# A decoder layer step on one core: V page numbers read anew, p_own turned through the T banks, and LayerNorm steps moved half a tile

## The chip, the cores and the metric

One Trainium2 chip, of which the kernel uses one core. The metric is the device time of one execution in microseconds (us); lower is better. TensorE is called PE here, VectorE DVE, ScalarE ACT, GpSimd POOL, and SyncE SP.

## What is computed

One inference step of one hybrid decoder layer, all in float32: a prompt of 512 tokens and 32 sample tokens (8 sequences of 4), width 1024.

```python
h = rms_norm(x, g_pre)
z = h @ w_in                     # q | k | v | ga | u | vs | gg, 3072 columns
att = attend(q, k, v)            # 8 query heads, 4 kv heads, head size 64
u = gelu(u); v = group_layer_norm(gelu(vs), g_sgu)
gm = u * (tril(w_spatial) @ v + b_spatial)   # chunks of 128 positions
mix = concat(att * silu(ga), gm * silu(gg))
y = x + rms_norm(mix @ w_out, g_post)
```

The prompt attends to itself (block-sparse causal; with 512 tokens all its blocks are kept). The sample sequences attend to 1024 past positions each, that is 8 pages of 128 positions, found through page_table: each query scores the four past blocks of 256 keys by their mean key, keeps the best three, and adds its own 4 new positions. So for each of the 8 sequences 8 K pages and 8 V pages are gathered by numbers that are data. Besides y, the new K and V rows and the normalised v rows of the sample are outputs.

## The kernel before

**One written-out order.** schedule() (lines 82 to 150) makes one list of steps, and each engine's program walks that list, doing its own part of each step. The big work is the input projection: 24 column tiles of 128, each in two halves of tokens (256 and 288), so 48 halves, which are ("Z", tile, half) in the list. A half is 24 float32 matmuls on PE (lines 1387 to 1391), in three products of high and low parts. side[h] holds the steps that stand behind half h, in the order of the calls of after(); steps given by an earlier call come first. So the order of the calls is the order of the work within a half.

**Steps around the change.** The sample's attention runs in two rounds r of four sequences. DSC makes scores on PE, DSM the choice of blocks and the maximum on DVE, DEX the exponentials on ACT (8 over pd, one over p_own, the probabilities of the new positions; lines 866 to 875). DPT turns them on PE: pd in two halves through the two T banks, of which ACT takes the first and DVE the second into pdT (lines 876 to 883, 1143 to 1148, 1439 to 1448). p_own is turned into a free part of O[0], and ACT copies it to p_ownT; the semaphores own_turned and p_own_turned guard both. DPV multiplies page pg of round r by the probabilities (lines 1449 to 1470). DOD divides, DOT turns the result and DVE copies it by heads into att_s, in four copies (lines 1157 to 1168). VSN (one for each token tile tt, 4 is the sample's) turns v_s on PE, and DVE sums it, subtracts the mean into vn in one instruction (line 1176), ACT squares, and DVE sums the squares (lines 1169 to 1179, 884 to 892). LN takes the square roots on ACT (894 to 896) and the reciprocals on DVE, and LNM multiplies by them. PSC, PN, PTR, PPV and ATT are the prompt's attention, units u = 0 to 15, one for each half from 30 on: scores, exponentials and normalisation, turn, product with V, result.

**T banks.** Two banks T[0] and T[1] are used in turn by all steps that turn something. T_FREED_BY (lines 156 to 162) lists for each use which engine frees it; bank_free(eng, n) waits until use n-2 has been freed. An engine works strictly in order, so a use that is freed late by ACT or DVE stops PE.

**ACT's tables.** GELU (u and v_s tiles), the exponentials (with them tanh) and the square root need different tables; a table load is put ahead of the first function of another table. Copies and squares need none.

**SP's queue.** SP issues all loads. pages(b, part) (lines 567 to 571) reads four page numbers of the table, which lies in SBUF, into registers of SP. load_k(m) reads the four numbers of its pages, keeps them in page_ids[m], and issues four DMAs of 128 KB into one of four slots (573 to 581). load_v(m), page m of 16, which is page pg of round r for all four sequences, takes four of the kept registers and issues four DMAs (583 to 592). load_w(m) issues 1 MB, the weights of tiles 2m and 2m+1. Each has a key, the half at which it is meant to go, and SP works through the list sorted by these keys (lines 609 to 630), strictly in order: each waits until its slot is free, for load_v m >= 4 until DPV m-4 is done. From half 10.5 the order is: load_k 8, 9, load_w 5, load_k 10, 11, load_v 0, 1, load_k 12, load_w 6, load_v 2, load_k 13, 14, load_v 3, load_k 15, load_w 7, load_v 4 to 7, load_w 8, load_v 8 to 11, load_w 9, load_v 12, 13, load_w 10, load_v 14, 15.

load_v 4 and 5 are waited for by DPV(0, 4) and DPV(0, 5) behind half 24, load_v 6 and 7 by those behind half 25. load_w m is waited for by ACT's split of tile 2m, which is done at half 0 of tile 2m-1 (line 807).

Of the kernel before, what the change touches and what calls it, by code (L numbers as in the profile page):

```python
# [81 lines left out]
def schedule():  # L82
# [24 lines left out]
    after(28, ("DEX", 1))  # L107
    for n, h in enumerate((24, 25, 28, 29)):
        after(h, ("VSN", n))
    after(25, ("DSC", 6), ("DSC", 7), ("DPV", 0, 6), ("DPV", 0, 7))  # L110
    after(26, ("DOD", 0), ("DSM", 1))
    after(28, ("DOT", 0))
    after(30, ("DPT", 1))
    for pg in range(8):
        after(31 + pg // 2, ("DPV", 1, pg))
    after(31, ("VSN", 4))
    after(32, ("LN",))
    for n, tt in enumerate((4, 0, 1, 2, 3)):
        after(33 + 2 * n, ("LNM", tt))
# [37 lines left out]
for _s in SCHEDULE:  # L157
    _by = {"WT": ["act", "act"], "WB": ["dve"], "KVN": ["act"],
           "DPT": ["act", "dve"], "DOT": ["dve"], "VSN": ["dve"], "PTR": ["dve", "dve"],
           "SP": ["dve"], "SPS": ["dve"]}.get(_s[0], [])  # L160
    T_OF[_s] = len(T_FREED_BY)
    T_FREED_BY.extend(_by)
# [69 lines left out]
def build(nc, x_prompt, x_sample, cache_k, cache_v, page_table, g_pre, w_in, g_sgu, w_spatial,  # L232
# [13 lines left out]
    with ExitStack() as ctx:  # L246
# [193 lines left out]
        own_turned, p_own_turned = sem("own_turned"), sem("p_own_turned")  # L440
# [103 lines left out]
        def _(sp):  # L544
# [28 lines left out]
            def load_k(m):  # L573

                ids = page_ids[m] = pages(m // 2, m % 2)
# [7 lines left out]
            def load_v(m):  # L583
# [5 lines left out]
                for b in range(4):  # L589
                    at = page_ids[2 * (4 * r + b) + pg // 4][pg % 4]  # L590
# [8 lines left out]
            page_ids = {}  # L599
# [9 lines left out]
            queue = []  # L609
# [141 lines left out]
        def _(act):  # L751
# [32 lines left out]
            for s in SCHEDULE:  # L784
# [81 lines left out]
                elif kind == "DEX":  # L866
                    r = s[1]
                    act.wait_ge(d_bias, r + 1)
                    if r:
                        act.wait_ge(t_full, T_OF["DPT", r - 1] + 2)  # L870
                        act.wait_ge(own_turned, r)
# [4 lines left out]
                elif kind == "DPT":  # L876
                    r, n = s[1], T_OF[s]
                    if r:
                        act.wait_ge(dpv, PAGES * r)
                    take(n, pdT[:, :, 0:4, :].rearrange("p x j (c q) -> p (j c) x q", q=8), T[n % 2][:, :].rearrange("p (n x q) -> p n x q", x=4, q=8))  # L880
                    act.wait_ge(own_turned, r + 1)
                    nc.scalar.activation(p_ownT[:, :].rearrange("p (b c q) -> p b c q", b=4, c=KVH),
                                         O[0][0:SMP, 256:256 + P].rearrange("p (c b q) -> p b c q", c=KVH, b=4), ACT.Copy).then_inc(p_own_turned, 1)
# [87 lines left out]
        def _(dve):  # L971
# [26 lines left out]
            for s in SCHEDULE:  # L998
# [158 lines left out]
                elif kind == "DOT":  # L1157
                    r, n = s[1], T_OF[s]
                    dve.wait_ge(t_full, n + 1)
                    for odd in range(2):  # L1160
                        at = odd * DEC_T * 2
                        heads = T[n % 2][odd * HD:(odd + 1) * HD, at:at + 2 * 144].rearrange("p (c x) -> p c x", c=2)[:, :, 0:P] \
                            .rearrange("p c (b k t g) -> p c b k t g", b=4, k=KVH, t=DEC_T)
                        for g in range(2):
                            ins = nc.vector.tensor_copy(att_s[g * HD:(g + 1) * HD, :, 16 * r:16 * r + 16].rearrange("p (c o) (b t) -> p o c b t", o=2, t=DEC_T)[:, odd],
                                                        heads[:, :, :, 0, :, g])
                            ins.then_inc(t_free["dve"] if odd and g else dve_chain, 1)
                    chain[0] += 3
                elif kind == "VSN":
# [4 lines left out]
                    link(nc.vector.tensor_reduce(ln_mu[0:R, 0, :], src, AX.X, ALU.add))  # L1174
                    vt = vn[0:R, tt, :].rearrange("p (g c) -> p g c", g=GRP)
                    nc.vector.scalar_tensor_tensor(vt, ln_mu[0:R, 0, :].unsqueeze(2).broadcast_to([R, GRP, GCH]), -1.0 / GCH, src,  # L1176
                                                   ALU.mult, ALU.add).then_inc(t_free["dve"], 1)
# [126 lines left out]
        def _(pe):  # L1304
# [45 lines left out]
            for s in SCHEDULE:  # L1350
# [88 lines left out]
                elif kind == "DPT":  # L1439
# [7 lines left out]
                    pe.wait_ge(own_taken, 1)  # L1447
                    nc.tensor.transpose(O[0][0:SMP, 256:256 + P], p_own[:, :], ident[:, :]).then_inc(own_turned, 1)
                elif kind == "DPV":
# [14 lines left out]
                    if pg == PAGES - 1:  # L1464

                        pe.wait_ge(p_own_turned, r + 1)
                        by, count = freed(T_FREED_BY, T_OF["KVN", 4])
                        pe.wait_ge(t_free[by], count)
# [145 lines left out]
```

## Time and profile before

| | us |
|---|---|
| median of 3 runs | 289.63 |
| lowest and highest of them | 286.58, 289.71 |
| the profiled execution's own time | 289.71 |
| its span on the core | 288.0 |
| its granted TensorE clock, mean | 0.997 |

The span runs from the first to the last record of the profiled execution; 1.7 us of its own time lie outside. Times in rows are us from the span's start.

### The profile page before, as it was taken

What the parts mean: (1) busy time and instruction counts of PE and PEld (TensorE: products, weight loads), DVE (VectorE), ACT (ScalarE), POOL (GpSimd) and SP (SyncE); (2) the same over time, 40 slices, a digit from 0 to 9 for tenths busy, and PEclk for the clock granted to TensorE, in tenths of its full rate; (3) what the DMA queues carried; (4) which work ended last, traced back from release to release, by engine and by line L of the source; (5) the groups of instructions that cost most, each with busy time, mean ns of one, the idle gap of its engine ahead of it and who ended that gap; (6) DMA issues with size and microseconds to landing.
All of it is one profiled execution on the core that took longest, in us unless ns stands there. A gap on an engine that the chain in (4) does not pass through costs nothing.

```text
span 288.0 us, 6070 instructions
## 1 busy us (share of the span) xinstructions
PE 277.6 (96%) x2139; PEld 239.9 (83%) x2140; DVE 197.1 (68%) x447; ACT 155.0 (54%) x353; POOL 69.8 (24%) x85
## 2 busy tenths in 40 slices
PE   8999999999999999999898999999999999999992
PEld 2698999898998988899786899998898976867881
DVE  0675886499936354746449788889989895827763
ACT  5475458642677131268786456556563662718511
POOL 4256402400121022331132353351531510000000
PEclk9999999999999999999999999999999999999998
DMA  6957795429999895913337009004006604040043
GB/s 223 325 163 202 239 266 139 148 76 274 236 300 264 266 346 134 339 43 114 119 98 234 2 0 230 28 7 143 0 2 221 237 1 148 0 147 2 18 179 112
DMA packets 37602, 43.39 MB, mean 151 GB/s; under 512 B 2963, under 2 KB 32659, under 8 KB 37572
## 3 DMA queue, kind: packets, MB, share of 16 engines
q1 hardware_dynamic: 36626, 40.25, 45.9%
q0 software_dynamic: 944, 2.75, 3.6%
q8 instruction: 17, 0.28, 0.4%
q14 instruction: 13, 0.11, 0.1%
q10 hardware_dynamic: 2, 0.00, 0.0%
HBM read 39.59 MB, written 3.41 MB: 149 GB/s over the span
## 4 chain that ended last, share of the span: by engine, by line
PE 74%; DVE 13%; ACT 8%; issue 4%; DVEq 0%; POOL 0%; ACTq 0%; POOLq 0%
PE Z L1388 12%; PE Z L1389 11%; PE Z L1390 11%; PE T L1309 4%; DVE probs L1207 3%; PE S L1427 3%; PE O L1525 2%; DVE pT_lo L1213 2%; PE Z L1345 2%; ACT probs L908 2%; PE O L1462 2%; PE Z L1314 2%; PE S L1345 2%; PE Z L1347 2%; PE S L1346 2%
## 5 line engine op out<-in xcount | busy, mean ns | idle before, releaser
L1388 PE MATMUL Z<-act_hi,w_hi 128*128 128x256 f32 (+1 forms) x352 | 104.0, 295 | 0.6 <-ACT zvs L841 0.3
L1389 PE MATMUL Z<-act_lo,w_hi 128*128 128x256 f32 (+1 forms) x352 | 101.6, 289 | 0.0
L1390 PE MATMUL Z<-act_hi,w_lo 128*128 128x256 f32 (+1 forms) x352 | 101.2, 287 | 0.0
L1388 PEld LDWEIGHTS Z<-act_hi,w_hi 128*128 128x128 f32 x352 | 66.3, 188 | 2.9 <-issue 2.0
L1389 PEld LDWEIGHTS Z<-act_lo,w_hi 128*128 128x128 f32 x352 | 66.3, 188 | 0.0
L1390 PEld LDWEIGHTS Z<-act_hi,w_lo 128*128 128x128 f32 x352 | 66.2, 188 | 0.0
L680 POOL TENSOR_TENSOR w_lo<-w_raw,w_hi 128x1024 fp32r<-128x1024 f32 x16 | 38.3, 2391 | 69.8 <-ACT w_hi L766 69.8
L766 ACT ACTIVATE w_hi<-w_raw 128x1024 fp32r<-128x1024 f32 x32 | 33.5, 1050 | 15.0 <-DMA w_raw<-in_w_out 9.9
L982 DVE TENSOR_TENSOR w_lo<-w_raw,w_hi 128x1024 fp32r<-128x1024 f32 x16 | 19.3, 1211 | 16.0 <-ACT w_hi L766 15.9
L908 ACT ACTIVATE probs<-S,nmax 128x128 f32<-128x128 f32 (+3 forms) x32 | 16.6, 524 | 23.1 <-DVE nmax L1197 15.7
L1084 DVE STREAM_TRANSPOSE kT<-k_ring 128x1024 f32<-128x1024 f32 x16 | 19.7, 1238 | 0.6 <-PE S L1427 0.5
L1207 DVE TENSOR_SCALAR probs<-probs,rsum 128x128 f32<-128x128 f32 (+3 forms) x32 | 15.6, 487 | 1.1
L1197 DVE TENSOR_REDUCE nmax<-S 128x1 f32<-128x128 f32 (+3 forms) x32 | 14.2, 482 | 1.0 <-PE S L1501 0.9
L1213 DVE TENSOR_TENSOR pT_lo<-T,pT_hi 128x128 fp32r<-128x128 f32 (+3 forms) x32 | 14.1, 482 | 0.4 <-ACT pT_hi L920 0.4
L1501 PE MATMUL S<-k_lo,q_st 128*128 128x256 f32 (+2 forms) x32 | 12.9, 405 | 0.0
L920 ACT ACTIVATE pT_hi<-T 128x128 fp32r<-128x128 f32 (+3 forms) x32 | 12.2, 440 | 0.3 <-PE T L1309 0.3
L1309 PE MATMUL T<-ident,probs 128*128 128x128 f32 x80 | 11.6, 273 | 0.7 <-DVE vn L1176 0.7
L850 ACT ACTIVATE th<-Z 128x256 f32<-128x256 f32 (+1 forms) x16 | 6.4, 400 | 10.6 <-PE Z L1390 10.4
L738 POOL TENSOR_TENSOR vn<-vn,g_sgu_bc 128x512 f32<-128x512 f32 (+1 forms) x5 | 6.4, 1281 | 23.1 <-DVE vn L1189 23.1
L1525 PE MATMUL O<-pT_hi,v_st 128*128 128x256 f32 x40 | 10.5, 290 | 1.2 <-DVE zga L1227 0.8
L1204 DVE RECIPROCAL rsum<-psums 128x1 f32<-128x1 f32 x32 | 5.2, 161 | 8.8 <-ACT probs L908 8.8
L1499 PE MATMUL S<-k_hi,q_st 128*128 128x256 f32 (+2 forms) x32 | 11.1, 347 | 0.0
(253 smaller groups left out, 537.1 us busy)
## 6 DMA issues: line engine op xcount, KB each, us to landing
w_raw<-in_w_in SPq DMA_DIRECT2D x11, 1024.0 KB, 6.6
k_ring<-in_cache_k SPq DMA_DIRECT2D x64, 128.0 KB, 2.9
v_ring<-in_cache_v SPq DMA_DIRECT2D x64, 128.0 KB, 4.2
w_raw<-in_w_out SPq DMA_DIRECT2D x8, 512.0 KB, 4.3
x_sb<-in_x_prompt SPq DMA_DIRECT2D x4, 512.0 KB, 6.5
x_res<-in_x_prompt SPq DMA_DIRECT2D x4, 512.0 KB, 5.6
out<-y_sb SPq DMA_DIRECT2D x8, 256.0 KB, 2.0
w_raw<-in_w_in SPq DMA_DIRECT2D x2, 512.0 KB, 8.2
```

What stands on the lines that cost most here:

```text
L680: nc.gpsimd.tensor_tensor(w_split_tile(False, n), w_tile(n), w_split_tile(True, n).bitcast(fp32), ALU.subtract)\
L766: nc.scalar.activation(w_split_tile(True, n), w_tile(n), ACT.Copy).then_inc(w_hi_done, 1)
L908: ins = nc.scalar.activation(probs[:, u % 2, g, 0:keys], S[:, g * 512:g * 512 + keys], ACT.Exp, bias=nmax[:, u % 2, g:g + 1], accum_out=ps ...
L982: nc.vector.tensor_tensor(w_split_tile(False, n), w_tile(n), w_split_tile(True, n).bitcast(fp32), ALU.subtract)\
L1084: nc.vector.transpose(kT[:, m // 2 % 2, m % 2, :, :, :].rearrange("p q a j -> p (q a j)"), k_slot(m).rearrange("p q c -> p (q c)")).then_i ...
L1207: nc.vector.tensor_scalar(part, part, rsum[:, u % 2, g:g + 1], 0.5, ALU.mult, ALU.mult).then_inc(p_norm, 1)
L1213: nc.vector.tensor_tensor(pT_lo[:, u % 2, 0:blocks, g, :], T[(n + g) % 2][:, 0:blocks * P].rearrange("p (j q) -> p j q", q=P), pT_hi[:, u ...
L1309: return nc.tensor.transpose(T[n % 2][0:out_rows, col:col + rows], in_, ident[0:rows, 0:rows])
L1388: mm(out, wh[:, k, :], act_hi[:, k, cols], start=(k == 0), stop=False)
L1389: mm(out, wh[:, k, :], act_lo[:, k, cols], start=False, stop=False)
L1390: last = mm(out, wl[:, k, :], act_hi[:, k, cols], start=False, stop=(k == KD - 1))
L1525: last = mm(O[o_bank(u)][:, 0:256], v_st[:, j, kvh, :], part[:, u % 2, j, :, :].rearrange("p g q -> p (g q)"), start=(j == 0 and e == 0), ...
```

## The change

- The own-position probabilities p_own are turned in DPT into a T bank, as its third use, freed by ACT. own_turned and p_own_turned go, with the waits on them; the last DPV of a round waits for the freeing of that third use instead.
- load_k keeps no page numbers. Four new entries find_v in SP's queue, with keys 11.7, 18.9, 23.2 and 28.9, read the V pages' numbers by 4 calls of pages each, and load_v uses these.
- DEX 1 stands behind VSN 2 and DOT 0 of half 28 in place of ahead of them. VSN 4 moves from half 31 to half 30, ahead of DPT 1. LN moves from half 32 to 31 and stands ahead of DPV there; LNM moves from 33, 35, ... to 32, 34, ...
- DOT's copies are eight, one for each head, in place of four.
- VSN makes the mean by an instruction of its own (tensor_scalar on 8 numbers a row) and then subtracts it.

```diff
-    after(28, ("DEX", 1))
-    for n, h in enumerate((24, 25, 28, 29)):
+    for n, h in enumerate((24, 25, 28, 29, 30)):
         after(h, ("VSN", n))
     after(25, ("DSC", 6), ("DSC", 7), ("DPV", 0, 6), ("DPV", 0, 7))
     after(26, ("DOD", 0), ("DSM", 1))
     after(28, ("DOT", 0))
+    after(28, ("DEX", 1))
     after(30, ("DPT", 1))
+    after(31, ("LN",))
+    for n, tt in enumerate((4, 0, 1, 2, 3)):
+        after(32 + 2 * n, ("LNM", tt))
     for pg in range(8):
         after(31 + pg // 2, ("DPV", 1, pg))
-    after(31, ("VSN", 4))
-    after(32, ("LN",))
-    for n, tt in enumerate((4, 0, 1, 2, 3)):
-        after(33 + 2 * n, ("LNM", tt))
...
-           "DPT": ["act", "dve"], "DOT": ["dve"], "VSN": ["dve"], "PTR": ["dve", "dve"],
+           "DPT": ["act", "dve", "act"], "DOT": ["dve"], "VSN": ["dve"], "PTR": ["dve", "dve"],
...
-                ids = page_ids[m] = pages(m // 2, m % 2)
+                ids = pages(m // 2, m % 2)
...
-                    at = page_ids[2 * (4 * r + b) + pg // 4][pg % 4]
+                    at = v_pages[m // 4][b][pg % 4]
...
-            queue = []
+            v_pages = {}
+
+            def find_v(m):
+
+                v_pages[m // 4] = [pages(4 * (m // PAGES) + b, m % PAGES // 4) for b in range(4)]
+
+            queue = [(at, find_v, m) for at, m in ((11.7, 0), (18.9, 4), (23.2, 8), (28.9, 12))]
...
                     if r:
-                        act.wait_ge(t_full, T_OF["DPT", r - 1] + 2)
-                        act.wait_ge(own_turned, r)
+                        act.wait_ge(t_full, T_OF["DPT", r - 1] + 3)
...
-                    act.wait_ge(own_turned, r + 1)
-                    nc.scalar.activation(p_ownT[:, :].rearrange("p (b c q) -> p b c q", b=4, c=KVH),
-                                         O[0][0:SMP, 256:256 + P].rearrange("p (c b q) -> p b c q", c=KVH, b=4), ACT.Copy).then_inc(p_own_turned, 1)
+                    take(n + 2, p_ownT[:, :].rearrange("p (b c q) -> p b c q", b=4, c=KVH), T[(n + 2) % 2][0:SMP, 0:P].rearrange("p (c b q) -> p b c q", c=KVH, b=4))
...
-                    for odd in range(2):
-                        at = odd * DEC_T * 2
-                        heads = T[n % 2][odd * HD:(odd + 1) * HD, at:at + 2 * 144].rearrange("p (c x) -> p c x", c=2)[:, :, 0:P] \
-                            .rearrange("p c (b k t g) -> p c b k t g", b=4, k=KVH, t=DEC_T)
-                        for g in range(2):
-                            ins = nc.vector.tensor_copy(att_s[g * HD:(g + 1) * HD, :, 16 * r:16 * r + 16].rearrange("p (c o) (b t) -> p o c b t", o=2, t=DEC_T)[:, odd],
-                                                        heads[:, :, :, 0, :, g])
-                            ins.then_inc(t_free["dve"] if odd and g else dve_chain, 1)
-                    chain[0] += 3
+                    for hd in range(HEADS):
+                        kvh, g = hd // 2, hd % 2
+                        frm = (kvh % 2) * HD
+                        src = T[n % 2][frm:frm + HD, (kvh // 2) * P:(kvh // 2 + 1) * P].rearrange("p (b k t g) -> p b k t g", b=4, k=KVH, t=DEC_T)[:, :, kvh, :, g]
+                        ins = nc.vector.tensor_copy(att_s[g * HD:(g + 1) * HD, kvh, 16 * r:16 * r + 16].rearrange("p (b t) -> p b t", t=DEC_T), src)
+                        ins.then_inc(t_free["dve"] if hd == HEADS - 1 else dve_chain, 1)
+                    chain[0] += HEADS - 1
...
+                    link(nc.vector.tensor_scalar(ln_mu[0:R, 1, :], ln_mu[0:R, 0, :], 1.0 / GCH, None, ALU.mult))
                     vt = vn[0:R, tt, :].rearrange("p (g c) -> p g c", g=GRP)
-                    nc.vector.scalar_tensor_tensor(vt, ln_mu[0:R, 0, :].unsqueeze(2).broadcast_to([R, GRP, GCH]), -1.0 / GCH, src,
-                                                   ALU.mult, ALU.add).then_inc(t_free["dve"], 1)
+                    nc.vector.tensor_tensor(vt, src, ln_mu[0:R, 1, :].unsqueeze(2).broadcast_to([R, GRP, GCH]), ALU.subtract).then_inc(t_free["dve"], 1)
...
-                    pe.wait_ge(own_taken, 1)
-                    nc.tensor.transpose(O[0][0:SMP, 256:256 + P], p_own[:, :], ident[:, :]).then_inc(own_turned, 1)
+                    bank_free(pe, n + 2)
+                    nc.tensor.transpose(T[(n + 2) % 2][0:SMP, 0:P], p_own[:, :], ident[:, :]).then_inc(t_full, 1)
...
-                        pe.wait_ge(p_own_turned, r + 1)
-                        by, count = freed(T_FREED_BY, T_OF["KVN", 4])
-                        pe.wait_ge(t_free[by], count)
+                        for use in (T_OF["DPT", r] + 2, T_OF["KVN", 4]):
+                            by, count = freed(T_FREED_BY, use)
+                            pe.wait_ge(t_free[by], count)
```

## Rows read from the trace of the kernel before

**Rows 1.** The page, busy time by engine (share, instructions).
```profile
PE 277.6 (96%) x2139; PEld 239.9 (83%) x2140; DVE 197.1 (68%) x447; ACT 155.0 (54%) x353; POOL 69.8 (24%) x85
```
**Rows 2.** The timeline of PE: start us, length us, operation, [idle before, releaser].
```profile
88.43 0.39 PE L1388 MATMUL Z<-act_hi,w_hi 128*128 128x256 f32 x1 [0.31 <-ACT zvs L841]
...
108.53 1.08 PE L1462 MATMUL O<-v_ring,pdT 128*32 128x258 f32 x16
...
133.24 1.29 PE L1309 MATMUL T<-ident,pd 128*128 128x128 f32 x8
134.37 0.27 PE L1448 MATMUL O<-ident,p_own 128*32 128x128 f32 x1
...
141.69 0.30 PE L1309 MATMUL T<-ident,probs 128*128 128x128 f32 x1 [0.74 <-DVE vn L1176]
...
154.16 0.36 PE L1525 MATMUL O<-pT_hi,v_st 128*128 128x256 f32 x1 [0.85 <-DVE zga L1227]
```
**Rows 3.** The timeline of SP's queue, DMA issues.
```profile
59.99 5.57 SPq L580 DMA_DIRECT2D k_ring<-in_cache_k  x8
...
67.60 5.69 SPq L580 DMA_DIRECT2D k_ring<-in_cache_k  x8
...
96.58 0.40 SPq L560 DMA_DIRECT2D w_raw<-in_w_in  x1
...
100.85 0.38 SPq L591 DMA_DIRECT2D v_ring<-in_cache_v  x1
```
**Rows 4.** The line of the page reads (L570) on SP, 66 to 68 us; ns min/median/max.
```profile
L570 SPq FUSED_REGOPS  x4: 147/150/152, 66.4 to 67.2; - x4
L570 SPq SEQ_ASSERT  x4: 18/18/18, 66.6 to 67.4; - x4
L570 SPq TENSOR_LOAD <-pages_i x1: 295/295/295, 66.1 to 66.1; - x1
```
**Rows 5.** The line of the K issues (L580) on SP, whole span.
```profile
L580 SPq FUSED_REGOPS  x64: 37/42/48, 15.6 to 96.0; - x64
...
L580 SPq DMA_DIRECT2D k_ring<-in_cache_k x64: 316/317/1197, 15.8 to 96.2; - x64
```
**Rows 6.** DMA issues at 97 to 99.3 and 99.6 to 101.3; last number us to landing.
```profile
v_ring<-in_cache_v SPq DMA_DIRECT2D x4, 128.0 KB, 5.1
...
v_ring<-in_cache_v SPq DMA_DIRECT2D x4, 128.0 KB, 4.3
```
**Rows 7.** Windows of 1 us: PE busy, granted clock, DMA share, GB/s.
```profile
282.00:283.00 1.00, 0.53 (x3) 1.00 0.00 0
...
286.00:287.00 1.00, 0.00 (x0) 0.65 1.04 385
```
**Rows 8.** The warm matmuls (L1314), at 0 to 9 and 13 to 14.3 us.
```profile
L1314 PE MATMUL Z<-warm x8: 606/631/631, 1.4 to 8.2; 128*128 128x512 bf16 x8
...
L1314 PE MATMUL Z<-warm x3: 379/379/380, 13.3 to 13.7; 128*128 128x512 bf16 x3
```
**Rows 9.** The timeline of ACT.
```profile
88.56 0.61 ACT L777 ACTIVATE pdT<-T 128x512 f32<-128x512 f32 x1
...
126.70 1.28 ACT L874 ACT_TABLE_LOAD   x1
...
130.22 0.68 ACT L892 ACTIVATE ln_sq<-vn 128x512 f32<-128x512 f32 x1
...
132.21 0.41 ACT L845 ACTIVATE zu<-Z 128x288 f32<-128x288 f32 x1
133.86 0.63 ACT L892 ACTIVATE ln_sq<-vn 128x512 f32<-128x512 f32 x1 [1.23 <-DVE vn L1176]
...
146.12 1.28 ACT L895 ACT_TABLE_LOAD   x1
```
**Rows 10.** A small tensor_scalar on DVE (L1060), of 4 numbers a row.
```profile
L1060 DVE TENSOR_SCALAR off<-ind x1: 170/170/170, 43.6 to 43.6; 128x4 f32<-128x4 f32 x1
```
**Rows 11.** The timeline of DVE.
```profile
131.54 0.84 DVE L1165 COPY q_s<-T 64x32 f32<-64x32 f32 x4
...
133.13 0.69 DVE L1176 SCALAR_TENSOR_TENSOR vn<-ln_mu,T 128x512 f32<-128x512 f32 x1
```

More of the change, by code:

```diff
@@ L439, in build @@
         dsc, down, own_taken = sem("dsc"), sem("down"), sem("own_taken")
-        own_turned, p_own_turned = sem("own_turned"), sem("p_own_turned")
         d_bias = sem("d_bias")
@@ L597, in load_first @@
                 sp.dma_start(dst, w_in_v[:, :, e * P:(e + 1) * P]).then_inc(w_first[e], 16)
-            page_ids = {}
             load_first(0)
@@ L1517, in _ @@
                         pe.wait_ge(own_taken, 1)
-                        pe.wait_ge(p_own_turned, 2)
                     for v in o_bank_before(u):
```

## The prediction, made before the change was run

> **What bounds the kernel now.** I read the page first, then PE's timeline, then SP's, ACT's and DVE's around the edits. The page says that TensorE (PE) is busy for 277.6 us of a span of 288.0 [rows 1]: of the 10.4 us that it is not, about 5.5 lie behind its last matmul, which ends near 282.5 [rows 7]. In the middle there is almost nothing to win: the two longest waits are 0.74 us at 141.7, where a probability turn needs the bank that VSN 4's subtraction on DVE still reads, and 0.85 us at 154.2 [rows 2]. So the question is not what the change saves, but whether it opens a hole in PE's work.
>
> The second thing to see is that SP, whose row looks idle as only DMA issues are drawn, has no rest where the change adds to it. From the issue at 59.99 to the one at 100.85 [rows 3] its 17 loads follow each other with gaps of 0.1 us, or of 1.5 to 2.0 us where a load_k reads four page numbers. No wait is left in this stretch: what is added in it moves all that follows.
>
> **The page reads on SP.** The change reads the V pages' numbers anew, 16 extra calls of pages(), four in each find_v. One call is a table read of 295 ns from 66.1 and four register operations and assertions, the last at 67.4 [rows 4]: 1.35 us. So a find_v takes 4 x 1.35 = 5.4 us. Their places in SP's queue, worked out from the keys: the first stands between load_k 9 and load_w 5, the second between load_k 15 and load_w 7, the third behind load_v 7, the fourth behind load_w 9. The first two fall in the full stretch: 10.8 us ahead of load_v 4 and 5. Also, a K issue carries an address operation of 42 ns [rows 5] that the V issues now lack, as they reuse K's registers; with new registers they need it: 24 issues up to load_v 5 at 0.04 us, 1.0 us. Together 11.8 us.
>
> How much room is there? Page 4's four issues take 5.1 us to land, page 5's 4.3, with the last of these at 100.85 [rows 3, 6]: pages 5 are there at about 105.2, pages 4 a microsecond earlier. PE starts on page 4 at 108.53 and on page 5 half a microsecond later [rows 2]: room 3.8 us for page 5, a little more for page 4. So PE is late by 11.8 - 3.8 = 8.0 us. From this I take 1.5 for transfers that land sooner when they are issued more thinly, estimated from the same rows (5.1 and 4.3 against 3 or so where the queue is thin): **6.5 us**. From below: were the calls to overlap down to their busy parts (0.295 + 4 x 0.165 = 0.96 us), 7.7 - 3.8 - 1.5 = 2.4 us. From above: at the whole 1.5 us from the read at 66.1 to the first issue behind it at 67.60 [rows 3, 4], eight calls are 12.0, and the loss 9.2 with nothing taken off. I take the value of the call's own rows. The weights that also slide (load_w 5, 6, 7) stay ahead of their use by my count: load_w 7 goes out at about 108 in place of 96.58 [rows 3], and its first user is half 26, behind the hole. The third and fourth find_v fall where SP waits today; load_w 8, which the third holds up by 5.4 us at most, is for half 30.
>
> The Trainium skill, "DMA: Bandwidth & Descriptors", section "Latency and other measured facts", gives a table read a floor of about 600 ns. This trace has 295 ns; by the page's figure the sum would be some 2.4 us more. The measured one decides.
>
> **The clock.** In this hole PE has nothing to do for about 6 us, DPV 4 and 5 at its end. The trace has one such idle time: PE ends at 282.5 with a granted clock of 1.00, and in 286 to 287 it is 0.65 on average, so it fell to half near 286.3 [rows 7]; 2.4 GHz becomes 1.2. At the kernel's start a warm matmul of 512 columns takes 606 to 631 ns, later 379 [rows 8], so work at the low level takes up to twice the time. How long it would stay low the trace doesn't show: at nothing the cost is 0, at the 12 us within which the slow start ends (1.4 to 13.3) it is 6. I take a third of the way between the ends, near 4 us at half speed: **1.9 us**. "TensorE: Matmul & The Clock Gate" of the Trainium skill, section "HAM oscillation", warns of just this: a wait for a DMA re-throttles the array and the next burst starts cold. By it this term is sure; by the rows it is likely.
>
> **The turn of p_own into a T bank.** It took a free part of O[0]; now it is the third user of two banks and waits for ACT to take the first half of pdT. In round 0 PE went on at 88.43, and ACT's take runs 88.56 to 89.17 [rows 2, 9]: 0.9 us late. That lies ahead of the hole, whose end is set by SP, so it costs nothing; without the hole it costs 0.9.
>
> In round 1 it meets the new order. I follow it on the old clock. VSN 2's square now precedes DEX 1 on ACT, so the exponentials with their load, 3.5 us (126.70 to 130.22), run 129.0 to 132.5 [rows 9]. Then a load of 1.28, the GELU of half 29 (0.4) and VSN 3's square end at 134.85, where before it was 134.49. DVE's sum for VSN 3 stands in front of VSN 4's steps: 134.9 to 135.55, then sum, new scaling (0.17 for one like it [rows 10], with its wait 0.2) and subtraction (0.69 each [rows 11]) until 137.2. But in the new schedule VSN 4 and DPT 1 follow half 30 at once: PE, through with it at 133.24, turns VSN 4 and the first half of pd until 134.2, and needs VSN 4's bank for the second: a wait of 3 us. Then ACT, in order, does VSN 4's square (0.63) and only then the take (0.6), to 138.4, and PE turns p_own to 138.7. There before it was at 134.4, with VSN 4's turn 134.8: 3.9 us lost. Given back: the waits of 0.74 and 0.85 us, covered by the delay. The table load of 1.28 us ahead of LN's square root [rows 9] follows GELU directly now, and one load in all goes; it is in the shadow of PE's matmuls and counted in these two. Net **2.3 us**, at least 0 (ACT and DVE are let go before PE by the first hole, but they depend on PE's halves again 15 us later), at most 4.5. A second drop of the clock in this wait may cost up to 2; I take 0.4.
>
> **Small operations on DVE.** DOT now has eight copies where four took 0.84 us [rows 11]; at 0.17 to 0.2 each that is 0.7 more, twice. The first is ahead of the VSN 3 sum, which waits for ACT anyway. The second, at 170.7, is ahead of a maximum that the scores wait for: 0.3, between 0 and 0.7. The scalings of VSN 0, 1 and 3 lie beside DVE's idle time. LNM and LN one half sooner move the same work.
>
> **Sum.** 6.5 + 1.9 + 2.3 + 0.4 + 0.3 = 11.4 us on the profiled execution's own 289.71 us (span 288.0 and 1.7 around it), which is the median of the runs shown (289.63) but for 0.1: **301 us**.
>
> **The rivals.**
> - No drop of the clock, since a few turns and V products break the idle time: the sum without 1.9 and 0.4, 299 us. For it: at the end of the trace the clock stayed whole for almost 4 us of idleness, and here page 4's products and a weight load may stand within the hole. Chance 0.20.
> - All larger: reads at 1.5 us each with nothing taken off (+2.7), clock low for longer (+2): 306 us. For it: v pages of a full queue land late. Chance 0.12.
> - Reads mostly hidden, by issues that today wait for the queue and then don't: 1 of 6.5 us is left, no clock term: 289.7 + 1 + 2.3 + 0.3 = 293.3. For it: a K issue takes 316 ns at least and 1197 at most [rows 5]; against: at the median of 317 few can be such. Chance 0.13.
> - Not slower: the missing table load and the early LN decide. If eight reads cost less than the room of 3.8 us (under 0.5 us each, were the engine to fetch them side by side) and VSN 4's bank is free before 134.2, only the gains of 0.74 and 0.85 stay: 288.3 us. Against: each call's assertions stand one behind another. Chance 0.08.
> - The change doesn't do what it says (the second read of the same table is merged with the first): as the one before with the turns' cost, 291 us. Chance 0.02.
>
> The forecast itself has 0.45, with a range of its own of 297 to 305. A measurement of this kernel can tell about 2% from no change, so 5.8 us. Slower by over 2% (above 295.4): nearly all of 0.45, 0.20 and 0.12, and a little of the fourth, 0.80; within 2%: 0.18; faster: 0.02. Range 293 to 308.
>
> **What would show it.** Right: 32 table reads in SP's row; load_v 4 issued near 109 and landed near 115; PE idle in front of DPV(0,4) by some 5 to 6 us, released by a DMA; the granted clock at half behind it; a wait in front of DPT 1's second half of about 3 us on DVE's VSN 4 subtraction, and one of about 1 us on ACT; one table load fewer on ACT. Wrong: v_ring never named as what PE waits for, reads well under 1.3 us, or PE's busy time and end unchanged. Above 308, a weight load came late, or the low clock lasted.

## The result and the profile after

The changed kernel takes **309.17 us** (median of 4 runs, 308.66 to 310.04) beside 289.50 for the one before (4 runs, 286.58 to 289.71): a ratio of 1.071 (1.064 to 1.078), slower. The prediction was 301.0 with a range of 293 to 308. The profiled execution took 307.59 us, with a span of 305.9.

The times of one kernel fall into two groups some 2.7 us apart (of 29 runs of before 10 lie at 286.05 to 287.65 and 19 at 289.11 to 290.32), and a run over 1.5% above the fastest of its kernel is left out of the figures below. A difference arises ahead of half 2: before's profiled execution begins it at 23.87, after's at 21.24, the others here between 20.27 and 23.94. So places are compared by the start of each Z half, counted from the start of half 2 in the same execution.

```
start of half, us after half 2's     before    after   later by
20   behind DPT 0                     64.56    65.40      0.84
25   behind DPV(0,4), DPV(0,5)        86.08    97.43     11.35
26                                    93.25   105.31     12.06
30                                   106.43   118.47     12.04
31   behind DPT 1                    111.34   130.00     18.66
34                                   131.42   149.03     17.61
36                                   143.51   161.10     17.59
37   behind LNM and DOT 1            148.19   168.00     19.81
41                                   168.39   188.32     19.93
42   behind an LNM                   173.90   194.61     20.71
47                                   202.23   222.76     20.53
```

So 20.53 us are lost, in four places: 0.84 at DPT 0, 11.2 around DPV(0,4), 5.6 around DPT 1 (6.6, of which 1.0 is won back by half 34), and 2.9 behind halves 36 and 41. From the page of after: the busy times, PE's row, the clock's, and the engines' shares of the chain that ended last:

```profile
PE 280.4 (92%) x2140; PEld 242.1 (79%) x2140; DVE 206.7 (68%) x460; ACT 154.0 (50%) x352; POOL 69.8 (23%) x85
...
PE   8999999999989908997599997999999999999992
...
PEclk9799999999999966999699999999999999999999
...
PE 50%; DVE 21%; SPq 13%; issue 8%; ACT 5%; DMA 2%; DVEq 0%; POOL 0%; ACTq 0%; POOLq 0%
```

PE was busy for 277.6 us [rows 1] and is now for 280.4, although it does the same work; the rest of the 20 is idleness. The 0 in PE's row shows where the largest piece lies, and the clock is at 6 tenths in that slice and the next. The clock's other 6 stands below the 5 in PE's row. SP's queue has 13% of the chain; before, it had no share in it. The waits of PE, from the view of waits (line, what for, us in total, times, longest):

```profile
PE O L1460 <- DMA v_ring<-in_cache_v: 9.0, 2, 8.6
PE T L1307 <- DVE vn L1175: 4.8, 1, 4.8
PE T L1307 <- DVE q_s L1164: 2.0, 1, 2.0
PE Z L1312 <- POOL warm L657: 1.4, 1, 1.4
PE T L1446 <- ACT pdT L780: 1.2, 1, 1.2
```

The fourth is as before, and no wait names a load of weights. The waits of 0.74 and 0.85 us [rows 2] are gone.

**The reads.** SP's queue after, where before it had the issues of [rows 3]:

```profile
57.32 5.56 SPq L578 DMA_DIRECT2D k_ring<-in_cache_k  x8
68.34 0.40 SPq L558 DMA_DIRECT2D w_raw<-in_w_in  x1
...
98.70 1.85 SPq L578 DMA_DIRECT2D k_ring<-in_cache_k  x4
106.37 0.41 SPq L558 DMA_DIRECT2D w_raw<-in_w_in  x1
106.97 9.13 SPq L589 DMA_DIRECT2D v_ring<-in_cache_v  x16
```

The two find_v are the gaps: 62.88 to 68.34, 5.46 us, and 100.55 to 106.37, 5.8 us with the work between two loads. The read itself, all over the span, beside [rows 4]:

```profile
L568 SPq FUSED_REGOPS  x128: 147/147/178, 13.7 to 142.3; - x128
L568 SPq SEQ_ASSERT  x128: 18/18/28, 14.0 to 142.5; - x128
L568 SPq TENSOR_LOAD <-pages_i x32: 293/300/496, 13.2 to 141.2; - x32
```

There are 32 table reads, with a median of 300 ns. load_w 7 goes out at 106.37 where it went at 96.58, and with the 2.63 us by which after's execution reached half 2 earlier that is a slide of 12.4. PE's timeline at the hole, and the DMA issues of the window 107 to 109 (the last number is us to landing, as in [rows 6]):

```profile
115.39 1.09 PE L1460 MATMUL O<-v_ring,pdT 128*32 128x258 f32 x8 [8.62 <-DMA v_ring<-in_cache_v]
116.89 1.09 PE L1460 MATMUL O<-v_ring,pdT 128*32 128x258 f32 x8 [0.41 <-DMA v_ring<-in_cache_v]
```
```profile
v_ring<-in_cache_v SPq DMA_DIRECT2D x4, 128.0 KB, 5.7
g_sgu_bc<-in_g_sgu POOLq DMA_DIRECT2D x1, 256.0 KB, 7.0
```

Those four belong to page 4; page 5's four have a median of 5.7 too. Before, the two groups had 5.1 and 4.3 us [rows 6]: with PE waiting for them, the pages landed later, not sooner. PE needs the last issue of a page: page 4's took 6.7 us (from 108.63) where it had taken 5.1 (from 98.95). A POOL load of 256 KB now runs beside them; before it was issued at 109.58, when pages 4 and 5 had landed. That it costs the difference was not tried. The other traces bear it out in part: page 5's four issues take 5.2 to 6.5 us in the six kernels in which this load goes out beside them, and 2.7 to 5.7 in the eight in which it goes later, but page 4's last issue took 6.6 in a_reads_early and 7.1 in b_own_T without it.

**The clock.** Windows of after. Behind the window and its length stand the busy us of PE, PEld, DVE, ACT and POOL, then the granted clock, the DMA share and GB/s:

```profile
108.00:110.00 2.00, 0.00 (x0) 0.00 (x0) 0.00 (x0) 0.00 (x0) 0.29 (x1) 1.00 0.99 343
110.00:111.00 1.00, 0.00 (x0) 0.00 (x0) 0.00 (x0) 0.00 (x0) 0.00 (x0) 0.51 1.09 368
...
116.00:120.00 4.00, 3.59 (x25) 2.30 (x18) 0.87 (x3) 0.00 (x0) 0.00 (x0) 0.50 0.64 205
120.00:122.00 2.00, 2.00 (x16) 2.00 (x16) 1.30 (x2) 0.63 (x1) 0.00 (x0) 0.94 0.00 0
...
147.00:148.00 1.00, 0.00 (x0) 0.00 (x0) 0.97 (x2) 0.00 (x0) 0.73 (x1) 0.78 0.00 0
148.00:154.00 6.00, 5.45 (x23) 4.87 (x24) 3.14 (x9) 4.17 (x9) 0.00 (x0) 0.50 0.02 4
```

PE stopped at 106.8. The clock was whole until 110, then 0.5, that is 1.2 GHz, until past 120: so the products of pages 4 and 5 ran at the low level, and each took 638 ns where it took 381. The clock falls again in the shorter wait at DPT 1.

**DPT 1.** DVE's timeline, where [rows 11] had one fused subtraction of 0.69, and POOL's:

```profile
145.01 0.67 DVE L1172 TENSOR_REDUCE ln_mu<-T 32x8 f32<-32x512 f32 x1
145.71 2.04 DVE L1173 TENSOR_SCALAR ln_mu<-ln_mu 32x8 f32<-32x8 f32 x1
147.79 0.68 DVE L1175 TENSOR_TENSOR vn<-T,ln_mu 32x512 f32<-32x512 f32 x1
...
184.96 2.46 DVE L1187 TENSOR_TENSOR vn<-vn,ln_rstd 128x512 f32<-128x512 f32 x1
187.34 1.59 DVE L1164 COPY q_s<-T 64x16 f32<-64x16 f32 x8
```
```profile
145.40 2.34 POOL L683 TENSOR_TENSOR w_lo<-w_raw,w_hi 128x1024 fp32r<-128x1024 f32 x1 [8.70 <-ACT w_hi L769]
...
184.49 2.38 POOL L683 TENSOR_TENSOR w_lo<-w_raw,w_hi 128x1024 fp32r<-128x1024 f32 x1 [6.87 <-ACT w_hi L769]
```

A scaling of 8 numbers a row took 2.04 us where one like it took 0.17 [rows 10]. It began 0.3 us after POOL's subtraction for the weight split of tile 16 and ended with it (147.75 and 147.74). The same pattern stands at 184.96: LNM, 0.68 us before, took 2.46 beside a later split of POOL's. So in two of PE's waits (4.84 and 2.00 us) there is a part that POOL caused, and the view of waits names DVE alone.

### The profile page after: what moved, and what is told of

The parts are those of the page before. It is cut to its first block, busy times and chain, and to the rows that moved or that the text cites. A ratio compares the mean times of both kernels' runs of the same rounds, so it can differ in the third digit from the quotient of the medians.

```text
span 305.9 us, 6291 instructions
## 1 busy us (share of the span) xinstructions
PE 280.4 (92%) x2140; PEld 242.1 (79%) x2140; DVE 206.7 (68%) x460; ACT 154.0 (50%) x352; POOL 69.8 (23%) x85
## 4 chain that ended last, share of the span: by engine, by line
PE 50%; DVE 21%; SPq 13%; issue 8%; ACT 5%; DMA 2%; DVEq 0%; POOL 0%; ACTq 0%; POOLq 0%
PE Z L1386 6%; PE Z L1387 5%; PE Z L1388 5%; SPq L568 5%; SPq L578 5%; DVE probs L1205 4%; SPq L589 3%; DVE pT_lo L1211 3%; DVE vn L1187 3%; PE T L1307 2%; ACT probs L908 2%; PE Z L1343 2%; DMA v_ring<-in_cache_v 2%; DVE O L1220 2%; PE S L1343 2%
## 5 line engine op out<-in xcount | busy, mean ns | idle before, releaser
L1386 PEld LDWEIGHTS Z<-act_hi,w_hi 128*128 128x128 f32 x352 | 67.4, 192 | 2.3 <-issue 2.0
L1387 PEld LDWEIGHTS Z<-act_lo,w_hi 128*128 128x128 f32 x352 | 67.3, 191 | 0.0
L1388 PEld LDWEIGHTS Z<-act_hi,w_lo 128*128 128x128 f32 x352 | 67.1, 191 | 0.0
L1460 PE MATMUL O<-v_ring,pdT 128*32 128x258 f32 x128 | 9.7, 417 | 9.0 <-DMA v_ring<-in_cache_v 9.0
L1205 DVE TENSOR_SCALAR probs<-probs,rsum 128x128 f32<-128x128 f32 (+3 forms) x32 | 16.4, 512 | 1.1
L1172 DVE TENSOR_REDUCE ln_mu<-T 128x8 f32<-128x512 f32 (+1 forms) x5 | 3.4, 688 | 18.4 <-PE T L1307 18.4
L1460 PEld LDWEIGHTS O<-v_ring,pdT 128*32 128x32 f32 x128 | 3.5, 113 | 12.5 <-DMA v_ring<-in_cache_v 10.1
L892 ACT ACTIVATE ln_sq<-vn 128x512 f32<-128x512 f32 (+1 forms) x5 | 3.1, 629 | 19.8 <-DVE vn L1175 19.8
```

Of the source, the lines that this page charges most:

```text
L1205: nc.vector.tensor_scalar(part, part, rsum[:, u % 2, g:g + 1], 0.5, ALU.mult, ALU.mult).then_inc(p_norm, 1)
L1386: mm(out, wh[:, k, :], act_hi[:, k, cols], start=(k == 0), stop=False)
L1387: mm(out, wh[:, k, :], act_lo[:, k, cols], start=False, stop=False)
L1388: last = mm(out, wl[:, k, :], act_hi[:, k, cols], start=False, stop=(k == KD - 1))
```

## The experiments

Kernels whose names begin with a are after with one edit undone or changed, those with b are before with one part of the change or a new edit. "Aligned" is the lateness of half 47 against before by the table's measure; after has +20.53. It comes from one profiled execution of each kernel. Ahead of their edits the kernels agree within 0.05 us, but for steps of 0.1 in b_reads_fill, 0.2 in b_sched and 0.8 in a_lnm_odd, all behind half 7.

**a_reads_kept**: after, but the K pages' numbers are kept for V as before, and no find_v.

```diff
-                ids = pages(m // 2, m % 2)
+                ids = page_ids[m] = pages(m // 2, m % 2)
-                    at = v_pages[m // 4][b][pg % 4]
+                    at = page_ids[2 * (4 * r + b) + pg // 4][pg % 4]
-            queue = [(at, find_v, m) for at, m in ((11.7, 0), (18.9, 4), (23.2, 8), (28.9, 12))]
+            queue = []
```

> The kernel after, but load_v takes the kept page numbers of load_k again (no find_v). Theory 1 (the 8 us wait for V pages is SP's issue time: 8 calls of pages() of 1.35 us, plus address operations): the wait in front of DPV(0,4) is gone, with the low clock behind it; PE reaches the next half of the projection 11.3 us sooner, so the time is about 309.2 - 11.3 = 297.9 us. Rival (the V pages land late because the transfer queue is crowded by the weight load just ahead of them, which stays): a wait of some 5 us is left, about 303 us or more.

Measured: 296.84 us (295.05 to 299.45) beside 289.65, ratio 1.029 (1.022 to 1.036); aligned +8.84, that is 11.69 less than after. No wait for v_ring is left; those of 4.8, 2.0 and 1.2 us stay as they were. The reads cost 11.7 us, the largest part by far, and the rest is independent of them.

**b_reads**: before with the find_v alone (the first four queue places of the change, nothing else).

> The kernel before, with the page reads of the change alone (find_v at its keys, nothing else). Theory 1 (these reads by themselves make the hole in front of DPV(0,4)): taking them out of the kernel after moved all halves from 25 on by 11.7 us; here DPT 0's turn costs nothing ahead of the hole, so the hole is 0.9 us longer: 289.6 + 12.5 = 302.1 us. Rival (the hole needs the shifted turns and steps as well): under 296 us.

Measured: 299.49 (298.80 to 301.26, 3 runs) beside 289.15, ratio 1.038 (1.029 to 1.048); aligned +11.66. It is the same size from the other side, but 0.8 less than expected: of the 0.9 by which the hole was to be longer without DPT 0's delay, 0.55 shows (11.77 from half 20 to 26, in after 11.22). The wait for v_ring is 9.4 us, longest 8.8.

**a_reads_early**: after with the first two find_v moved ahead in SP's queue.

```diff
-            queue = [(at, find_v, m) for at, m in ((11.7, 0), (18.9, 4), (23.2, 8), (28.9, 12))]
+            queue = [(at, find_v, m) for at, m in ((8.2, 0), (8.3, 4), (23.2, 8), (28.9, 12))]
```

> The kernel after, with the first two find_v (keys 11.7 and 18.9) moved to keys 8.2 and 8.3, where SP waits for 8.4 us (51.6 to 60.0 in the trace of before) in front of load_k 8. The same 16 calls, the same DMAs. Theory 1, in the form that only the place of the reads costs: 10.9 us of reads begin at about 49, end near 60, 2.5 us later than load_k 8 goes today; the V pages lose at most 2.5 us of their room of 3.8: no wait in front of DPV(0,4), 298 to 299 us. Rival (the new registers or the reads themselves cost wherever they stand, or the queue is crowded): the wait stays over 5 us, over 303 us.

Measured: 303.57 (302.81 to 304.43, 3 runs), ratio 1.055 (1.047 to 1.063); aligned +13.28, 7.25 less than after. PE still waits for v_ring:

```profile
PE O L1460 <- DMA v_ring<-in_cache_v: 2.3, 2, 1.6
```

I had expected the reads to be hidden nearly whole in SP's wait for a K slot ahead of load_k 8. They stand behind load_w 4, issued at 51.02, which itself waits for the split of its tile; 10.9 us of reads don't fit into the rest of the wait, and load_k 8, issued at 64.00 in an execution whose half 2 begins at 23.70, is 4.2 us late (before 59.99 and 23.87). The clock fell here too, to 0.50 from 112 to 114. So the place of a read on SP decides most of its price, but this place is not free.

**b_reads_fill**: b_reads with 72 matmuls more on PE in the hole.

```diff
+                    if (r, pg) == (0, 4):
+                        for f in range(72):
+                            mm(O[0][:, 0:256], w_split_tile(True, 12)[:, f % KD, :], act_hi[:, f % KD, 0:256], start=True, stop=True)
                     pe.wait_ge(v_in[m % 4], 64 * (m // 4 + 1))
```

> As b_reads, but PE fills most of the hole with 72 matmuls of 256 columns (8.5 us at full clock) into a part of O[0] that nothing reads, ahead of its wait for page 4. They are extra work that the output does not use. The transfers are the same, so what differs is the clock. Theory 1 with a clock term: the granted clock stays 1.00, and DPV 4 and 5, VSN 0's turn and half 25 run at their usual length: 1.5 to 2 us less than b_reads, 300.3 us. Rival (the clock costs nothing, as the work behind the hole is bound by the second page's transfer): the same as b_reads within 0.5 us; or the filler runs over the hole, and the time is more.

Measured: 298.38 (297.05 to 300.47), ratio 1.038 (1.030 to 1.046); aligned +10.61, 1.05 less than b_reads. Its windows and PE's timeline (the filler ends at 114.31):

```profile
110.00:114.00 4.00, 4.00 (x36) 4.00 (x35) 0.00 (x0) 0.00 (x0) 0.00 (x0) 1.00 0.88 261
114.00:116.00 2.00, 0.95 (x11) 0.27 (x9) 0.00 (x0) 0.00 (x0) 0.00 (x0) 1.00 1.06 359
116.00:120.00 4.00, 3.58 (x31) 3.17 (x32) 1.58 (x3) 0.63 (x1) 0.00 (x0) 1.00 0.48 151
```
```profile
114.98 0.64 PE L1470 MATMUL O<-v_ring,pdT 128*32 128x258 f32 x8 [0.67 <-DMA v_ring<-in_cache_v]
116.42 0.64 PE L1470 MATMUL O<-v_ring,pdT 128*32 128x258 f32 x8 [0.79 <-DMA v_ring<-in_cache_v]
```

The clock stays whole and the hole stays: its end is the landing (PE still waits 0.67 us behind the filler). Counted from DPV(0,4) to half 26, b_reads takes 11.05 us and this kernel 9.60 (before 8.59): the low clock costs 1.45 us there. Of that 0.4 is not won by half 47, since page 4 landed later by as much in this execution. The other 1.0 us is page 5, which PE can't take right behind page 4.

**b_own_T**: before with p_own turned into a T bank, its third use (and the waits that go with it).

```diff
-           "DPT": ["act", "dve"], "DOT": ["dve"], "VSN": ["dve"], "PTR": ["dve", "dve"],
+           "DPT": ["act", "dve", "act"], "DOT": ["dve"], "VSN": ["dve"], "PTR": ["dve", "dve"],
-                    pe.wait_ge(own_taken, 1)
-                    nc.tensor.transpose(O[0][0:SMP, 256:256 + P], p_own[:, :], ident[:, :]).then_inc(own_turned, 1)
+                    bank_free(pe, n + 2)
+                    nc.tensor.transpose(T[(n + 2) % 2][0:SMP, 0:P], p_own[:, :], ident[:, :]).then_inc(t_full, 1)
```

> The kernel before, with p_own turned into a T bank as DPT's third use, nothing else. Theory (the prediction's): 0.9 us in round 0, as in all traces so far; in round 1, in the old order, ACT takes the first half of pd at 135.6 to 136.2 and PE comes at 134.4: 1.8 us, of which the later waits of 0.74 and 0.85 us give back most: 289.6 + 0.9 + 0.4 = 290.9 us. Rival (the shifted parity of all later T bank uses costs or gains by itself): more than 1 us away from that.

Measured: 292.00 (290.56 to 292.46), ratio 1.012 (1.005 to 1.020), too small to settle by 2%; aligned +2.70: 0.9 at DPT 0 and 1.9 at DPT 1. The view of waits has 2.9 us for ACT's pdT in two waits, the longest 1.7. The waits of 0.74 and 0.85 us stay, which I had expected to give back most of the delay at DPT 1; they go by the new order, not by this delay.

**b_sched**: before with the change's order alone (DEX 1, VSN 4, LN and LNM moved).

> The kernel before, with the schedule of the change alone (DEX 1 behind VSN 2 and DOT 0; VSN 4, LN and LNM half a tile sooner); VSN fused, DOT by four copies, p_own by O[0], kept page numbers. Theory 2 (DPT 1's second half waits for VSN 4's subtraction, 2.5 us without the small operation): of it 1.4 us come back as the two old waits go. Theory 3: LNM on POOL's splits adds 1.8 to 2.2. Together 289.6 + 1.1 + 2.0 + up to 1 for a low clock = 292.7 to 293.7 us. Rival (the loss of round 1 comes from the third T use, not from the order): at most 2 us over before, 291.5.

Measured: 291.87 (290.38 to 292.15, 5 runs), ratio 1.013 (1.006 to 1.020), too small to settle by 2%; aligned +2.89, of which 0.22 stood there ahead of half 30. The pieces, each against before: +2.94 from half 30 to 31, -1.35 to 32 and -1.09 from 33 to 34 (the two old waits and their followers, given back), +1.47 from 36 to 37 and +0.81 from 41 to 42.

```profile
PE T L1308 <- DVE vn L1175: 2.6, 1, 2.6
PE Z L1313 <- POOL warm L653: 1.4, 1, 1.4
PE T L1308 <- DVE q_s L1164: 1.3, 1, 1.3
```

So the order alone gives back almost all that it costs at DPT 1, and its net loss is at LNM: the place where the prediction had nothing. Behind its wait of 2.6 us at DPT 1 (132.25 to 134.80) the clock stayed whole:

```profile
134.00:135.00 1.00, 0.20 (x2) 0.20 (x3) 0.71 (x2) 0.22 (x1) 1.00 (x1) 1.00 0.00 0
135.00:137.00 2.00, 2.00 (x18) 1.90 (x17) 1.56 (x4) 1.06 (x4) 1.10 (x1) 1.00 0.00 0
```

**a_vsn_fused**: after with the mean subtracted in one instruction as before, no tensor_scalar.

```diff
-                    link(nc.vector.tensor_scalar(ln_mu[0:R, 1, :], ln_mu[0:R, 0, :], 1.0 / GCH, None, ALU.mult))
-                    nc.vector.tensor_tensor(vt, src, ln_mu[0:R, 1, :].unsqueeze(2).broadcast_to([R, GRP, GCH]), ALU.subtract).then_inc(t_free["dve"], 1)
+                    nc.vector.scalar_tensor_tensor(vt, ln_mu[0:R, 0, :].unsqueeze(2).broadcast_to([R, GRP, GCH]), -1.0 / GCH, src,
+                                                   ALU.mult, ALU.add).then_inc(t_free["dve"], 1)
```

> The kernel after, with VSN's mean subtracted by the one fused instruction of before (no small tensor_scalar). Theory 2 (in VSN 4 that small operation on 8 numbers took 2.04 us and not 0.17, as it waited for POOL's weight split from 145.4 to 147.7): PE's wait in front of DPT 1's second half falls from 4.84 to 2.8 us, and the clock may not fall there: 1.9 us or, with the clock, 3 us less, 306 to 307.3 us. Rival (the 2 us are a wait for ACT's square that the trace puts on the wrong instruction): the wait stays over 4.5 us, and the time within 0.3 us of 309.

Measured: 307.62 (304.87 to 308.01), ratio 1.060 (1.054 to 1.066); aligned +18.26. From half 30 on it wins 2.81 us on after (at half 30 it was 0.54 later, as its hole happened to be longer). PE's wait fell from 4.8 to 2.5, but another of 0.48 for ACT's pdT followed it, and the clock fell here all the same, for about 3 us of work in place of 6:

```profile
152.00:154.00 2.00, 2.00 (x9) 2.00 (x10) 0.46 (x2) 1.95 (x5) 0.00 (x0) 0.50 0.01 4
```

The 2.81 us hold both the scaling and this shorter stretch. The subtraction that is left reads one operand from the T bank and ran beside POOL's split, unhindered:

```profile
148.73 0.68 DVE L1174 SCALAR_TENSOR_TENSOR vn<-ln_mu,T 32x512 f32<-32x512 f32 x1
```
```profile
148.41 2.35 POOL L683 TENSOR_TENSOR w_lo<-w_raw,w_hi 128x1024 fp32r<-128x1024 f32 x1 [8.48 <-ACT w_hi L769]
```

**a_split16_dve**: after with the low part of tile 16's weights made on DVE, so that POOL is idle beside VSN 4.

```diff
-    return "pool" if n in (0, 1, 5, 6) or 13 <= n <= NT else "dve"
+    return "pool" if n in (0, 1, 5, 6) or 13 <= n <= NT and n != 16 else "dve"
```

> The kernel after, with the weight split of tile 16 on DVE in place of POOL, so that POOL is idle while VSN 4 runs. Theory 2 (the small operation of VSN 4 waits for POOL): it takes 0.17 us as its four sisters. DVE has 1.2 us of split more in that place, so PE's wait of 4.84 us falls only to 4.0 to 4.3, and the time is 308 to 309. Rival (the operation is slow for its 32 rows or its place in the order): it stays near 2 us and the wait grows to 6.

Measured: 309.53 (308.76 to 310.35) beside 289.27, ratio 1.075 (1.068 to 1.082); aligned +20.07, 0.46 less than after. DVE's timeline:

```profile
147.90 1.22 DVE L982 TENSOR_TENSOR w_lo<-w_raw,w_hi 128x1024 fp32r<-128x1024 f32 x1 [0.26 <-ACT w_hi L769]
149.04 0.67 DVE L1172 TENSOR_REDUCE ln_mu<-T 32x8 f32<-32x512 f32 x1
149.75 0.16 DVE L1173 TENSOR_SCALAR ln_mu<-ln_mu 32x8 f32<-32x8 f32 x1
```

With POOL idle, the very same scaling takes 0.16 us. Its 1.9 us were POOL's. The time is hardly better, as the split now stands in front on DVE for 1.22.

**a_lnm_odd**: after with LNM back at halves 33, 35, ...

```diff
-        after(32 + 2 * n, ("LNM", tt))
+        after(33 + 2 * n, ("LNM", tt))
```

> The kernel after, with LNM at halves 33, 35, 37, 39, 41 as before (LN stays at 31). Theory 3 (LNM at an even half falls on POOL's weight split, and takes 2.46 us and not 0.69 at 184.96 and 208.84): both are back at 0.69, PE's wait of 2.0 us for DOT 1's bank is gone, 2.2 us less, 307.0 us. Rival (DOT's eight copies, 1.59 us and not 0.84, make that wait): it stays at 1.5 us or more, about 308.7.

Measured: 306.84 (305.82 to 307.64), ratio 1.061 (1.058 to 1.065); aligned +19.71. At half 30 it was 1.64 us later than after, ahead of anything that the edit touches; from there on it wins 2.46 on after. The line of LNM, first here and then in after (ns min/median/max):

```profile
L1187 DVE TENSOR_TENSOR vn<-vn,ln_rstd x5: 672/684/686, 167.7 to 213.5; 128x512 f32<-128x512 f32 x4, 32x512 f32<-32x512 f32 x1
```
```profile
L1187 DVE TENSOR_TENSOR vn<-vn,ln_rstd x5: 670/2202/2459, 161.3 to 208.8; 128x512 f32<-128x512 f32 x4, 32x512 f32<-32x512 f32 x1
```

The wait for q_s fell from 2.0 to 0.4 us, with the same eight copies. From half 36 to 37 this kernel still loses 0.60 us against before, which leaves DOT's copies as its cause; the rest of the 2.22 that after loses there was LNM.

**b_as_odd, b_ln31, b_as_ln**: could the same reading help before? There AS, one multiplication of 128 columns behind half 40, took 2.06 us beside POOL's split. b_as_odd moves it behind half 41; b_ln31 moves LN to 31, as the change does; b_as_ln does both.

```diff
-    after(32, ("LN",))
+    after(31, ("LN",))
     for n, tt in enumerate((4, 0, 1, 2, 3)):
+        if tt == 3:
+            after(41, ("AS",))
         after(33 + 2 * n, ("LNM", tt))
-    after(40, ("AS",))
```

> The kernel before, with AS (one small multiplication on DVE, which at half 40 took 2.06 us beside POOL's weight split) moved to half 41, ahead of LNM 3. Theory 3 (such a DVE operation is held up by a running POOL operation): it takes under 0.3 us; in that stretch DVE is in the chain that ends last, so up to 1 us less, 288.5 us. Rival (the operation is slow for its layout): 2.0 us there too, no gain.

> The kernel before, with LN at half 31 in place of 32 (behind VSN 4, which stays). The square root's table load then follows GELU's and one load of 1.28 us goes. Theory: PSC 1's exponentials come 1.7 us later, PSC 2's 1.9 us sooner; the wait of 0.85 us before PPV 1 goes, and a new one of 0.3 to 0.5 us may come before PSC 2: 0 to 0.5 us less, 289.0 us. Rival (the load was hidden, and the delay of PSC 1 shows): up to 1 us more.

> Both of these edits on the kernel before. They touch stretches 45 us apart and should add: 0.5 to 1.5 us less than before, 288.0 to 289.0 us.

Measured, all beside the same 29 runs of before (289.27, 286.05 to 290.32), 12 runs each: b_as_odd 288.29, ratio 0.999 (0.995 to 1.003), aligned -1.14; b_ln31 286.44, ratio 0.996 (0.991 to 1.000), aligned -0.87; b_as_ln 287.96, ratio 0.997 (0.993 to 1.000), aligned -1.70. AS takes 0.28 us in b_as_odd, and the wait of 0.85 us is gone in b_ln31. By the aligned count both edits help, and together they give 1.70 of the 2.01 us of their sum. By the medians none is told from before, since the gains are smaller than the distance between the two groups and a median falls in one or the other.

## Why the prediction missed

It said slower, by the right first cause, and missed the size: 11.4 us foretold, 20.5 lost by the aligned count, 19.7 by the medians, which is above its range. Three steps failed: the 1.5 us taken off for transfers, the scaling at 0.17 us, and LNM at nothing. Step by step:

- **Eight reads on SP, 11.8 us of slide.** Right but for 0.6: 12.4. That they lie in a stretch without a wait, and that PE stops for v_ring, was right too, and so was the 1.35 us of a call. The Trainium skill's floor of about 600 ns for a table read ("DMA: Bandwidth & Descriptors", "Latency and other measured facts") is not what the 32 reads show: 293 to 496 ns, median 300.
- **"From this I take 1.5 for transfers that land sooner."** This step failed, in sign. The pages took 5.7 us where they had taken 5.1 and 4.3, and page 4's last issue 6.7 and not 5.1. PE came to page 4 9.5 us late (115.39 - 21.24 against 108.53 - 23.87), not 6.5: that issue slid by 12.3 us, its transfer took 1.6 longer, and 4.4 of this fell into the room that the page had before. Page 5 then cost 1.0 more. A stalled PE didn't thin the queue: load_w 7, a megabyte, still goes out right ahead of the pages, and the DMA share was 0.99.
- **The clock, 1.9 us.** Right in kind: it fell in the hole, and its price in b_reads is 1.45 where it falls and 1.05 at the end. "TensorE: Matmul & The Clock Gate", section "HAM oscillation", of the Trainium skill says that a wait for a DMA lets the array fall back and the next burst starts cold: the trace agrees, at 0.50 until past 120. The hole from DPT 0 to half 26 cost 12.06 in all against 8.4 foretold.
- **0.9 at DPT 0, swallowed by the hole.** Right: 0.84 there, and page 4 reached PE at nearly the same time without it (93.94 us behind half 2 in b_reads, 94.15 in after).
- **DPT 1, net 2.3 and 0.4 for the clock.** The wait on DVE's subtraction came as named, at 4.84 instead of 3. The term that was mis-sized is the new scaling, "0.17 for one like it": it took 2.04 beside POOL's weight split. b_own_T and b_sched, with the fused form, lose less; a_vsn_fused puts the price of the scaling, with what it adds at the low clock, at 2.81, and a_split16_dve shows POOL as its cause. The clock fell too, to 0.50 for the 6 us behind, where I had put 0.4 on a chance. From half 31 to 32 after loses 0.05 us and b_sched, at the whole clock, wins 1.35, which puts the price at 1.4. The waits of 0.74 and 0.85 us went as foretold, but by the order and not by the delay. The wait on ACT of about 1 us is not there: the turns before it took 1.12 us at the low clock, and ACT was done. Net 5.55 against 2.7. ACT has one table load fewer, as counted.
- **"LNM and LN one half sooner move the same work."** This step failed. LN's half is right (b_ln31 wins), but LNM's even halves are those at which POOL splits weights: 2.2 us at half 36 and 0.8 at 41, with DOT's 0.6 among them (0.3 foretold). The trace of before had shown what this costs, in two rows that I hadn't looked at: AS, and a normalisation of 128 columns.

```profile
190.94 2.06 DVE L1255 TENSOR_TENSOR zga<-zga,q_s 128x128 f32<-128x128 f32 x1
...
204.20 1.89 DVE L1207 TENSOR_SCALAR probs<-probs,rsum 128x128 f32<-128x128 f32 x1
...
206.19 0.29 DVE L1207 TENSOR_SCALAR probs<-probs,rsum 128x128 f32<-128x128 f32 x1
```

Those are rows of DVE's timeline before, beside POOL's splits of 190.46 and 203.60; the last is the same operation once POOL is done.

The differences add up: hole 12.06 instead of 8.4, DPT 1 5.55 instead of 2.7, LNM and DOT 2.94 instead of 0.3, together 9.1 on the 11.4. From the parts, b_own_T 2.70, b_sched 2.67 (without the 0.22 ahead of its edit), the scaling 2.81 and DOT 0.6 make 8.8 of the 8.84 of a_reads_kept, and the reads are the other 11.69. That sum is closer than it deserves, and this is luck: b_own_T has a wait on ACT at DPT 1 that after doesn't have, and neither it nor b_sched has the low clock. Of the rivals, "all larger" (306, 0.12) was nearest, and its reason, that pages of a full queue land late, is what came; its other terms did not, neither a read of 1.5 us nor a clock that stays low for longer. What stays open is why the pages landed later: POOL's load of g_sgu beside them is a candidate that was argued and not tried, and by the traces it isn't all of it.

## What to carry to other kernels

Before a step is moved, compare the maximum of its group with the median and look at what POOL does at the new place: a DVE operation on SBUF took 3.6 to 13 times its time beside a POOL operation here, and no view names the one as the other's releaser. Register reads on the engine that issues the loads are work like any other: count them, and place them only where that engine waits for longer than they take. An estimate that takes something off a loss needs a row that shows it.

## What the runs showed of the hardware

- DVE is held by a running POOL tensor_tensor from SBUF: a scaling of 8 columns 0.16 to 2.04 us, a multiplication of 512 columns 0.68 to 2.46, one of 128 columns 0.28 to 2.06. Each ended with POOL or at most 0.6 us behind it, and POOL kept its 2.34 to 2.47 us. An instruction with one operand in PSUM ran beside it in 0.68. The Trainium skill, "SBUF — State Buffer", section "Who interferes with whom", has this as an exclusive lock on a port pair: a tensor_scalar in a two-port mode or an instruction with two SBUF inputs is blocked for the whole of a GpSimd instruction that began first. The trace agrees in each of these cases, the free one too; in which mode the scaling ran, no row shows.
- A wait of 8.6 us on PE, and one of 4.8, took the granted clock to 0.50; in the first it was still whole from 108 to 110, with PE idle since 106.8. The price was 1.45 us for the first kind (b_reads against b_reads_fill) and about 1.4 for the second (after against b_sched), much less than the idleness. Of two waits of 2.5 and 2.6 us at DPT 1, the one in a_vsn_fused, with 0.48 more behind it, was followed by a clock of 0.50, and the one in b_sched was not. In a_reads_early waits of 1.55 and 0.79 us, with only page 4's products between them, were followed by 0.50 too.
- Four register operations and assertions around a table read cost SP more than the read itself: 0.66 us of a call's 1.35, beside 0.30.
